# Norm statistics from sums of two squares, and new orders of interleaving, in a hybrid decoder step on eight cores

### What does this kernel compute?

```python
def rmsnorm(x, g):
    xf = x.astype(jnp.float32)
    y = xf * lax.rsqrt(jnp.mean(xf * xf, axis=-1, keepdims=True) + EPS)
    return (y * g.astype(jnp.float32)).astype(x.dtype)
...
    for l in range(DEPTH):
        h = rmsnorm(x, norm_mix_pre[l])
        ...
        mix = jnp.concatenate([ya, yb, yc, yd], axis=-1) @ w_out[l]
        x = x + rmsnorm(mix, norm_mix_post[l])
        h = rmsnorm(x, norm_ffn_pre[l])
        ff = (jax.nn.silu(h @ w_gate[l]) * (h @ w_up[l])) @ w_down[l]
        x = x + rmsnorm(ff, norm_ffn_post[l])
```

### What does the change do?

ScalarE writes each square as float32 into one of two buffers (SQ2M or SQ2F, the upper halves of SQM and SQF). VectorE adds the two of a pair into bfloat16 (`pair`), and TensorE sums four tiles in place of eight. A square waits until the pair ahead of it has been added (`pair_ahead`), and the first addition of a statistic until TensorE has read the statistic ahead of it. The steps `sq`, `wo` and `d` now stand on VectorE too, and `PLACES` has new digits in all its rows.

```diff
@@ PLACES @@
     "PE": (
         "",
-        "90002222022210025211702100401122121312032031211a000000500000",
-        "0d0000000000000000050000a00500002360a04223214230208a00000050",
...
+        "4000050000a005000281702001401122121312032031211a000000005000",
+        "0d0000000000000000005000a005000290a04223214023208a0000000500",
...
     "ACT": (
         "",
-        "900020600060100070309010104010502020402050300403020303050000",
-        "009000000000101010105000e00010002090a04070200a02000a03030205",
...
+        "1020105000e0001000a09010005010502020402050300403020202020500",
+        "009000000000101010105000e0001000b0a04070205007000a0302020600",
...
     "DVE": (
         "",
-        "070205020401070004040c0300000004030401050b000000000000000000",
-        "0102020207000000000002020a02010601070c0305030000000000000000",
...
+        "010202020209030106080b01030000040303020503040005000500040004",
+        "10010202020101010102020209030106080c030503040008000d00030006",
...
+def pair_ahead(kind, g, j):
+
+    if j > 0:
+        return (kind, g, j - 1)
+    if kind in (1, 4):
+        return (3 if kind == 1 else 4, g - 1, 3) if g > 0 else None
+    return (kind - 1, g, 3)
...
+        SQ2M = SQM[:, 4:8].rearrange("p k n -> p (k n)").bitcast(F32).rearrange("p (a n) -> p a n", a=2)
+        SQ2F = SQF[:, 4:8].rearrange("p k n -> p (k n)").bitcast(F32).rearrange("p (a n) -> p a n", a=2)
...
-            for k in range(4):
+            for k in range(2):
                 pool.wait_ge(x_in[0][k], ("x", 0))
@@ tensor @@
             def stats(g, kind):
                 f = mbank.take(pe, ("nst", kind, g), 2 if kind in (3, 4) else 0, 2, act_done, ("ln", kind, g))
                 src = SQF if kind == 4 else SQM
-                for k in range(8):
-                    pe.wait_ge(act_done, ("sq", kind, g, k))
-                    mm = two_halves(f, ONEB[:], src[:, k], k, 8)
+                for j in range(4):
+                    pe.wait_ge(dve_done, ("sp", kind, g, j))
+                    mm = two_halves(f, ONEB[:], src[:, j], j, 4)
                 mm.then_inc(pe_done, ("nst", kind, g))
@@ scalar @@
+            def square(kind, g, k, x):
+                if pair_ahead(kind, g, k // 2):
+                    act.wait_ge(dve_done, ("sp",) + pair_ahead(kind, g, k // 2))
+                out = (SQ2F if kind == 4 else SQ2M)[:, k % 2]
+                act.act(out if kind in (1, 3) else halves(out), x, AF.Square).then_inc(act_done, ("sq", kind, g, k))
...
-                    act.act(SQM[:, k], XB[g % 2][:, k], AF.Square).then_inc(act_done, ("sq", 1, g, k))
+                    square(1, g, k, XB[g % 2][:, k])
...
@@ vector @@
+            def pair(kind, g, j):
+                out, sq = (SQF, SQ2F) if kind == 4 else (SQM, SQ2M)
+                if j == 0 and pair_ahead(kind, g, 0):
+                    dve.wait_ge(pe_done, ("nst",) + pair_ahead(kind, g, 0)[0:2])
+                dve.wait_ge(act_done, ("sq", kind, g, 2 * j + 1))
+                dve.tt(out[:, j], sq[:, 0], sq[:, 1], ALU.add).then_inc(dve_done, ("sp", kind, g, j))
+
+            def sq(g, q):
+                pair(1, g, q)
+
+            def wo(g, m):
+                if m % 2 == 1:
+                    pair(2, g, m // 2)
+
+            def down(g, m, a):
+                if a == 1 and m % 2 == 1:
+                    pair(4, g, m // 2)
...
             def r2(g, k):
+                if k in (3, 5, 7, 8):
+                    pair(3, g, (3, 5, 7, 8).index(k))
                 if k < 8:
                     dve.wait_ge(act_done, ("rs", 2, g))
```

More of the change, by code:

```diff
@@ L188 @@
         "",
-        "90002222022210025211702100401122121312032031211a000000500000",
-        "0d0000000000000000050000a00500002360a04223214230208a00000050",
[L191 to L195, removed]
+        "4000050000a005000281702001401122121312032031211a000000005000",
+        "0d0000000000000000005000a005000290a04223214023208a0000000500",
+        "0d0000000000000000005000a005000290a04223214023208a0000000500",
+        "0d0000000000000000005000a006000290a04223214023208a0000000500",
+        "0d0000000000000000005000a005000290a04223214023208a0000000500",
+        "0d0000000000000000005000a005000290a04223214023208a0000000500",
+        "0d0000000000000000005000a005000290a04223214023208a0000000500",
         "090000000000000000000000000000000000000000000000000000000000",
@@ L200 @@
         "",
-        "900020600060100070309010104010502020402050300403020303050000",
-        "009000000000101010105000e00010002090a04070200a02000a03030205",
[L203 to L207, removed]
+        "1020105000e0001000a09010005010502020402050300403020202020500",
+        "009000000000101010105000e0001000b0a04070205007000a0302020600",
+        "009000000000101010105000e0001000b0a04070205007000a0302020600",
+        "009000000000101010105000f0001000b0a04070205007000a0302020600",
+        "009000000000101010105000e0001000b0a04070205007000a0302020600",
+        "009000000000101010105000e0001000b0a04070205007000a0302020600",
+        "009000000000101010105000e0001000b0a04070205007000a0302020600",
         "009000000000000000000000000000000000000000000000000000000000",
@@ L212 @@
         "",
-        "070205020401070004040c0300000004030401050b000000000000000000",
-        "0102020207000000000002020a02010601070c0305030000000000000000",
[L215 to L220, removed]
+        "010202020209030106080b01030000040303020503040005000500040004",
+        "10010202020101010102020209030106080c030503040008000d00030006",
+        "10010202020101010102020209030106080c030503040008000d00030006",
+        "10010202020101010102020209030107080c030503040008000d00030006",
+        "10010202020101010102020209030106080c030503040008000d00030006",
+        "10010202020101010102020209030106080c030503040008000d00030006",
+        "10010202020101010102020209030106080c030503040008000d00030006",
+        "100102020201000000000000000000000000000000000000000000000000",
         "",
@@ L888, in wo @@
                 act.act(halves(MO[:, m]), f, AF.Copy).then_inc(act_done, ("mo", g, m))
-                act.act(halves(SQM[:, m]), f, AF.Square).then_inc(act_done, ("sq", 2, g, m))
+                square(2, g, m, f)
             def r2(g, i):
@@ L894, in r2 @@
                     act.wait_ge(dve_done, ("x2", g, k))
-                    act.act(SQM[:, k], XB[g % 2][:, k], AF.Square).then_inc(act_done, ("sq", 3, g, k))
+                    square(3, g, k, XB[g % 2][:, k])
             def gate(g, j):
@@ L914, in down @@
                 act.act(halves(FF[:, m]), f, AF.Copy).then_inc(act_done, ("ff", g, m))
-                act.act(halves(SQF[:, m]), f, AF.Square).then_inc(act_done, ("sq", 4, g, m))
+                square(4, g, m, f)
             steps = {"sq": sq, "stats": stats, "ac": ac, "bp": bp, "bw": bw, "dg": dg, "cv": cv, "zb": zb, "ln1": ln1, "ln2": ln2,
@@ L1265, in up @@
                     dve_done, ("fu", g, j))
-            steps = {"dw": dw, "h": h, "au": au, "ab": ab, "ab2": ab2, "bp": bp, "pa": pa, "pb": pb, "da": da, "da2": da2,
+            steps = {"dw": dw, "sq": sq, "wo": wo, "d": down, "h": h, "au": au, "ab": ab, "ab2": ab2, "bp": bp, "pa": pa, "pb": pb, "da": da, "da2": da2,
                      "ln1": ln1, "ln2": ln2, "ln3": ln3, "p1a": p1a, "p1b": p1b, "p1c": p1c, "k1": k1, "p1d": p1d, "s0": s0,
```

### Where does the old version spend its time?

The page is one execution under the profiler, slowest core; times in us unless marked ns, Lnnn a source line. Parts: engine busy times, 40 slices in busy tenths (PEclk is TensorE's granted clock), DMA queues, the critical chain, the costliest instruction groups (busy, mean ns, idle before and its releaser), DMA issues.

```text
span 1733.3 us, 37928 instructions; the slowest of 8 cores (1723.0 to 1733.3 us)
## 1 busy us (share of the span) xinstructions
PE 1613.4 (93%) x14064; PEld 1300.8 (75%) x14064; DVE 839.3 (48%) x1790; ACT 756.5 (44%) x1180; POOL 518.5 (30%) x966
## 2 busy tenths in 40 slices
PE   5666999999999999999999889999999999999995
PEld 3434877888778887888878668688887888778884
DVE  5546535346444555354563545534555355535312
ACT  2455345432655335543455325463355543554111
POOL 2411443223234221223413333222332422222220
PEclk9957999999999999999999999999999999999998
DMA  9934998886769856459948999767666975535542
GB/s 211 250 73 105 203 212 196 119 223 184 166 146 215 243 144 161 116 168 230 232 116 187 220 224 223 141 118 206 197 168 140 217 245 140 154 112 149 180 128 99
DMA packets 128563, 301.69 MB, mean 174 GB/s; under 512 B 23424, under 2 KB 36864, under 8 KB 128384
## 3 DMA queue, kind: packets, MB, share of 16 engines
q0 software_dynamic: 92192, 246.67, 61.2%
q1 hardware_dynamic: 36192, 52.60, 9.8%
HBM read 282.48 MB, written 70.97 MB: 204 GB/s over the span
## 4 chain that ended last, share of the span: by engine, by line
PE 79%; DMA 6%; ACT 4%; SPq 4%; DVE 4%; issue 2%; POOL 0%; DVEq 0%; ACTq 0%; POOLq 0%
PE pf L94 50%; PE pm L94 28%; SPq L130 4%; ACT L100 2%; DMA XB<-x 2%; DMA WR<-w_in_u 2%; DVE FFR L103 1%; DMA UDX<-FFR 1%; DVE NTMP L111 1%; ACT TMPF L100 1%; ACT RSTM L100 1%; DMA WR<-w_down_u 1%; DMA XB<-xT 1%; ACT FFR L100 0%; DMA wb<-WR 0%
## 5 line engine op out<-in xcount | busy, mean ns | idle before, releaser
L94 PE MATMUL pf<-HF,WR 128*128 128x272 bf16 x5632 | 686.3, 282 | 19.0 <-ACT TMPF L100 7.5
L94 PEld LDWEIGHTS pf<-HF,WR 128*128 128x128 bf16 x5632 | 550.5, 99 | 136.0 <-issue 30.5
L130 POOL DMA_DIRECT2D WR<-wb x520 | 279.0, 538 | 746.0 <-PE pf L94 451.7
L94 PE MATMUL pf<-ACTB,WR 128*128 128x272 bf16 x2816 | 335.5, 280 | 0.8 <-DMA WR<-w_down_u 0.8
L94 PEld LDWEIGHTS pf<-ACTB,WR 128*128 128x128 bf16 x2816 | 275.1, 98 | 53.5 <-issue 2.3
L94 PE MATMUL pm<-H,WR 128*128 128x272 bf16 x2240 | 272.6, 280 | 17.7 <-DMA WR<-w_in_u 13.0
L103 DVE TENSOR_TENSOR ACTB<-pf,TMPF 128x544 bf16<-128x544 f32 x176 | 127.2, 723 | 319.6 <-PE pf L94 206.7
L94 PEld LDWEIGHTS pm<-H,WR 128*128 128x128 bf16 x2240 | 218.3, 98 | 64.2 <-issue 23.7
L100 ACT ACTIVATE TMPF<-pf 128x544 f32<-128x544 f32 x176 | 109.9, 624 | 304.0 <-PE pf L94 276.4
L100 ACT ACT_TABLE_LOAD x123 | 157.8, 1283 | 84.0 <-PE pm L94 50.8
L100 ACT ACTIVATE MR<-pm 128x544 f32<-128x544 f32 (+4 forms) x184 | 95.0, 526 | 187.4 <-PE pm L94 187.2
(11 more groups left out here) (122 smaller groups left out, 1311.0 us busy)
## 6 DMA issues: line engine op xcount, KB each, us to landing
WR<-wb POOLq DMA_DIRECT2D x488, 256.0 KB, 3.8
wb<-WR POOLq DMA_DIRECT2D x176, 256.0 KB, 7.7
WR<-w_down_u POOLq DMA_DIRECT2D x64, 256.0 KB, 6.0
WR<-w_gate_u POOLq DMA_DIRECT2D x48, 256.0 KB, 7.8
WR<-w_up_u POOLq DMA_DIRECT2D x48, 256.0 KB, 7.8
WR<-w_in_u POOLq DMA_DIRECT2D x40, 256.0 KB, 10.3
XB<-xT SPq DMA_DIRECT2D x32, 272.0 KB, 9.7
x<-FFR SPq DMA_DIRECT2D x32, 272.0 KB, 12.9
```

The lines of the kernel that those rows point to most:

```text
L94: return Ins(self.h and self.h.matmul(out, lhsT=lhsT, rhs=rhs, start=start, stop=stop))
L130: return Ins(self.h and self.h.dma_start(out=out, in_=in_))
```

### How long did it take before?

| what | value |
|---|---|
| median of 3 runs | 1731.25 us (1729.68 to 1845.5) |
| profiled execution, its own time and its span | 1734.8 us, 1733.3 us |
| spans of the eight cores | 1723.0 to 1733.3 us |
| PE busy | 1613.4 us (93%), 14064 matmuls |
| DVE busy | 839.3 us (48%), 1790 instructions |
| ACT busy | 756.5 us (44%), 1180 instructions |
| POOL busy | 518.5 us (30%) |
| chain that ended last | PE 79%, DMA 6%, ACT 4%, SyncE's queue 4%, DVE 4% |

### Faster or slower?

Run time stayed within half a per cent, up by 0.21%.

The changed kernel takes 1735.2 us (median of 14 runs) against 1731.5 us (14 runs): a ratio of 1.0021, 95% interval 1.0011 to 1.0030. It is not 26 us faster but 3.6 us slower (some 2 to 5 us): little, but clear of the noise. In some executions the cores of one die run at a lower granted clock and take longer; ratios leave these executions out. The profiled execution took 1734.6 us with a span of 1733.0 us on its slowest core.

The account below looks back on a forecast made before the run. TensorE was taken to bound the kernel, busy 206.67 of 210 us in the stretch from 340 to 550 us. The terms -29 + 5 - 2 = -26 us gave 1705 us, 8 times in 10 between 1690 and 1724.

Parts of the forecast that it names:

- additions in chains that nothing covers: First tile's residual-and-squares chain, 2.9 us for four additions, and first, second and last statistic, 2.2 us: 5 us added.
- TensorE bounds the passes, and additions on VectorE hide there: Six middle tiles: work taken from TensorE is time; VectorE's extra 92 us is hidden under gate, up and down matmuls.
- the price of the removed matmuls: Norm statistics on TensorE: 256 matmuls fewer at 0.126 us make 32 us, about 3 off the path: 29 us saved.
- the first statistic gains one addition: First statistic: one addition more; the first, second and last statistic gain one each, 2.2 us together.
- the chain of the third statistic: First tile, residual and squares in a chain on VectorE: four additions add 2.9 us.
- I count 2 us back: Second stretch: the new order starts gate matmuls before the second tile's eight squares (4.47 us), winning 2 us.
- The feared way: ScalarE waits for VectorE's additions behind mixer waits, delaying TensorE's banks: 92 us against 29, about 1790 us; over 2% slower: 0.05.

### Why was the prediction wrong?

The forecast was 1705 us (1690 to 1724), from three terms: 29 us for TensorE's halved sums, less 5 us for additions in chains that nothing covers, and 2 us back from the new order. The measured outcome is 1735.2 us against 1731.5 us, 1.0021. The main cause: what the halved sums save while TensorE is the bound, 21.5 us, is given back by additions in the first tile (13.7 us) and by the new orders of interleaving (11.4 us). -21.5 + 13.7 + 11.4 = 3.6 us, and the two kernels are 3.6 us apart. Two ways lead to the 13.7 us: with the first tile summed from eight squares again the change lost 13.7 us, and a kernel with all additions and all matmuls took 13.7 us more than one with the new orders alone. With the second the sum closes by construction, so the test is that both ways agree; as each term has an interval of 3 to 4 us to either side, that they agree to a tenth is luck, and that the three terms are there and large is not.

**Right: TensorE bounds the passes, and additions on VectorE hide there.** With each added tile summed twice, which puts back the matmuls alone, the kernel took 21.5 us more than the change. VectorE's busy time rose from 839 to 928 us, and the passes show no new wait for its sums. Busy share was not the trouble.

**Mis-sized: the price of the removed matmuls.** I took 0.126 us each from a group's busy time and 29 us in all; the runs show 21.5 us. A step of 16 matmuls goes by in 1.86 us in the passes, 0.116 us each. By that price the term would still be some 27 us (an estimate, for the 232 matmuls removed outside the first tile's three statistics); why 5 us less showed is open.

**The step that failed first: "the first statistic gains one addition", 0.7 us.** It gained nearly 10 us. The first normalised tile started at 28.8 us on the mean of the cores instead of 19.0. The new addition was put on an engine whose program began with a wait for the constants, a transfer queued behind the x tile; VectorE sat idle for 11.26 us on core 0, until 20.08 us, though both squares were written by 9.1 us. In the kernel before, nothing that TensorE needed that early stood behind that wait, so it cost nothing and did not show. With the wait moved behind the first four additions alone, the kernel took 0.9974 of the time before, 8.1 us less than the change. I had counted the operation's duration, and not read what stands ahead of it in its engine's program. The change also issued the weight transfers some 3.6 us earlier, and the constants landed at 19.1 us instead of 17.0; that this made the wait longer by some 2 us is likely but was not run alone.

**Nearly right: the chain of the third statistic.** In the first tile the residual, the squares and the additions run one behind another. I counted 2.9 us; the traces show 3.69 us for a pair against 3.05 us, some 2.6 us for four. With the first tile's three statistics summed from eight squares as before, and everything else changed, the kernel took 0.9942 of the time before, 13.7 us less than the change. That is the constants' wait (8.1 us), this chain (2.6 us), about 1 us of additions in the first statistic that stays when the wait is moved, and some 2 us that were not placed, less than the interval.

**The other step that failed: "I count 2 us back" for the new order.** The new orders put into the kernel before, with its eight squares, cost 11.4 us (1.0066). Two mechanisms were seen. First, starting the gate matmuls ahead of the second tile's statistic lets TensorE begin them at the lower clock: on one core 80 matmuls took 14.87 us, where the old order ran 16 sums at the lower clock in 4.22 us and then 32 feed-forward matmuls in 3.87 us at the upper one. From the feed-forward operand of the first tile to its first down projection the new orders take 3.3 us more on the mean of the cores (164.4 against 161.1). That is read from the traces; this part of the order was not run alone. Second, the new order leaves ScalarE one step less between a statistic and the next Silu: TensorE's wait there rose from 0.46 to about 1.3 us in six passes. With that sum alone moved one step earlier in the changed kernel, the wait was 0.46 us again and the time fell by 4.0 us. Behind the sum ScalarE loads a function table, takes Ln and Exp, and loads the next table. The table load itself is 1.28 us, and Ln starts 0.02 us behind its end. The Trainium skill ("ScalarE: Activation LUTs", section "What ACT_TABLE_LOAD costs") gives 1283 ns for the load and about 2.66 us for a switch with its drain; the trace agrees on the load and shows no more than 1.3 us for the switch.

**The feared way, half right.** I named as the strongest way to the other side additions that wait in order behind other work on VectorE, in all passes, for 1790 us. An addition did wait so, but once, at the start, and for a transfer and not for the mixers' work.

**What stays open.** 3.3 us (read from traces) and 4.0 us (tested) of the orders' 11.4 us are placed; some 4 us are not. In the one execution profiled of each, the new orders alone cost only 6.2 us by the last pass on the mean of the cores. It is not that the slowest core falls further behind the others: over all compared runs the mean span of the eight cores rises by 11.7 us (1727.0 to 1738.7), as much as the slowest core's (1732.4 to 1744.5). The two profiled executions simply lie closer together than the runs do, so their traces do not show the whole cost. Pairs with all the old orders were not tried: the old digits give VectorE no place for the additions. A kernel with the sum one step earlier and the first tile's eight squares together was not run either.

### What carries over to other kernels?

An operation moved to a less busy engine inherits everything that stands ahead of it in that engine's program: look for waits at the start of the program that cost nothing so far because nothing urgent stood behind them. Price a saving stage by stage, and leave a stage alone in which nothing covers the added latency: with the first tile on the old path the same idea is 0.6% faster, not 0.2% slower. When a change brings a new order along, run that order alone on the old kernel; here it cost half of what the idea saved. Prefer more than one execution when a few microseconds are to be placed: here two single ones showed 6 of 11 us.

### What did the runs show of the hardware that was not expected?

- How long TensorE stays at its lower clock differed with what it found behind a chain of waits. Behind the same chain, in the same five microseconds (160 to 165 us, core 5), the granted clock was 1.00 where 16 ready sums had come first, and 0.50 where matmuls fed one tile at a time by VectorE had. All eight cores agree: 5 to 7.5 us behind the start of the feed-forward operand it was 0.86 to 1.00 in the one order and 0.50 to 0.55 in the other. In this case the work that was ready in full was the better choice there, though it was not the most urgent.
- An addition of two float32 tiles of 128x544 into bfloat16 took 0.72 to 0.73 us, and a float32 square 0.65 us, as the rows of before gave for like shapes. No price of an operation on VectorE or ScalarE was the error; positions were.
